# Four groups of transposes moved one granule or more later, and the post-norm variance put ahead of a vector product

## The diff under test

Four groups of transposes, with the copies that read them, change place: `mqT` from ahead of product gv to ahead of its second granule; `ffT10` from ahead of granule 1 of ffd0 to ahead of granule 3; `ryT0` from ahead of ret11 to ahead of its second granule; `bkT1` from ahead of the second granule of moba4 to behind moba4. The copy of `bkT1` on VectorE goes from between the probabilities of heads 1 and 2 to behind the unit moba4. In the post-norms the variance is computed before the product with the gains rather than after it. Besides, the norms' semaphores become two counted ones.

```diff
-            pe.wait_ge(sem("mq_unit"), 1)
-            for b in range(2):
-                turn_rows("mqT", MQ, b)
-            product("gv", (xTh, xTl))
+            def turn_mq():
+                pe.wait_ge(sem("mq_unit"), 1)
+                for b in range(2):
+                    turn_rows("mqT", MQ, b)
+
+            product("gv", (xTh, xTl), before={1: turn_mq})
...
-                    if q == 1:
+                    if q == 3:
                         ff_turned(10)
...
-            turn_ret(0)
-            product("ret11", (xTh, xTl))
+            product("ret11", (xTh, xTl), before={1: lambda: turn_ret(0)})
...
-            def turn_second():
-                turn_moba("bqT", BQ, "bq_rot", 1)
-                turn_moba("bkT", BK, "bk_rot", 1)
-
-            product("moba4", (xTh, xTl), before={1: turn_second})
+            product("moba4", (xTh, xTl), before={1: lambda: turn_moba("bqT", BQ, "bq_rot", 1)})
+            turn_moba("bkT", BK, "bk_rot", 1)
             for h in range(4):
                 turn_probs("bpT", h, bprob, "b_prob")
...
# ScalarE: the copies follow
-            unit("gv", rows("gv", lambda t: GV[:, t, :], "x0"))
+            unit("gv", mq_turned, rows("gv", lambda t: GV[:, t, :], "x0"))
...
-            split(G["ffd0"] + RING)
-            ff_high(10)
-            for g in range(G["ffd0"] + 1, GEND["ffd0"]):
+            for g in range(G["ffd0"], GEND["ffd0"]):
                 split(g + RING)
+                if g == G["ffd0"] + 2:
+                    ff_high(10)
...
-            ry_high(0)
-            unit("ret11", gate_rows(3), lambda: ry_high(1), lambda: gate_log_rows(3))
+            unit("ret11", lambda: ry_high(0), gate_rows(3), lambda: ry_high(1), lambda: gate_log_rows(3))
...
# VectorE (its ff_low and ry_low move like ff_high and ry_high)
+            def variance(p, t):
+
+                dve.wait_ge(sem(f"{p}_ss"), ss_count(p, 1, t))
+                nc.vector.scalar_tensor_tensor(out=S(f"{p}_var", t, t + 1), in0=S(f"{p}_ss", 2 * t, 2 * t + 1), scalar=EPS,
+                                               in1=S(f"{p}_ss", 2 * t + 1, 2 * t + 2), op0=ALU.add,
+                                               op1=ALU.add).then_inc(sem(f"{p}_var"), 1)
...
                 def go(t):
+                    variance(p, t)
                     gained(p, name, 1, k)((t,))
                     residual(p, name, after, (t,))
...
             moba_probs(0)
             moba_probs(1)
-            bk_turned(1)
             moba_probs(2)
             moba_probs(3)
             unit("moba4")
+            bk_turned(1)
             for h in (1, 3):
                 turned("bpT", h, bpT[:, h, :, :])
```

More of the change, by code:

```diff
@@ L196 @@
 AUX = plan_aux()
+NORMS = {key: n + 1 for n, key in enumerate(
+    ("mem", "x0", "mk", "mq", "go", "fq", "fk", "x1", "x2", "ro", "x3", "x4", "x5"))}
 CONST = {}
@@ L488, in power @@
             def power(key, n):
-                pool.wait_ge(sem(f"{key}_var"), 1)
+                pool.wait_ge(sem("norm_var"), NORMS[key])
                 nc.gpsimd.tensor_tensor(S(f"{key}_rstd", 0, n), S(f"{key}_var", 0, n),
-                                        K("minus_half").broadcast_to([P, n]), ALU.pow).then_inc(sem(f"{key}_rstd"), 1)
+                                        K("minus_half").broadcast_to([P, n]), ALU.pow).then_inc(sem("norm_rstd"), 1)
             def per_head(rows):
@@ L497, in times_head @@
             def times_head(rows, key):
-                pool.wait_ge(sem(f"{key}_rstd"), 1)
+                pool.wait_ge(sem("norm_rstd"), NORMS[key])
                 v = per_head(rows)
@@ L505, in head_norm @@
                 if before:
-                    pool.wait_ge(sem(before), 1)
+                    pool.wait_ge(sem("norm_var"), NORMS[before])
                 nc.gpsimd.tensor_tensor(sq[:, :, :], rows[:, :, :], rows[:, :, :], ALU.mult).then_inc(sem(f"{key}_sq"), 1)
@@ L518, in _ @@
             head_norm("mk", "mk", MK, None)
-            head_norm("mq", "mq", MQ, "mk_var")
+            head_norm("mq", "mq", MQ, "mk")
             wait_drained(pool, "gqk", 1)
@@ L534, in _ @@
                 wait_read(pool, "o", t)
-            pool.wait_ge(sem("mq_var"), 1)
+            pool.wait_ge(sem("norm_var"), NORMS["mq"])
             nc.gpsimd.tensor_tensor(sq[:, :, :], go[:, :, :], go[:, :, :], ALU.mult).then_inc(sem("go_sq"), 1)
@@ L541, in _ @@
             times_head(GG, "go").then_inc(sem("go_unit"), 1)
-            head_norm("fq", "fq", FQ, "go_var")
-            head_norm("fk", "fk", FK, "fq_var")
-            pool.wait_ge(sem("fk_var"), 1)
+            head_norm("fq", "fq", FQ, "go")
+            head_norm("fk", "fk", FK, "fq")
+            pool.wait_ge(sem("norm_var"), NORMS["fk"])
             for n in range(2):
@@ L1233, in go @@
                 def go():
-                    act.wait_ge(sem(f"{key}_rstd"), 1)
+                    act.wait_ge(sem("norm_rstd"), NORMS[key])
                     for t in range(2):
@@ L1338, in _, with mq_turned @@
             free(nc.scalar.activation(S("dec"), o[:, 0:8], ACT.Exp, scale=tau), "dec")
[L1339 to L1342, removed]
-            unit("gv", rows("gv", lambda t: GV[:, t, :], "x0"))
+            def mq_turned():
+                act.wait_ge(sem("q_gains"), 1)
+                for b in range(2):
+                    o = wait_aux(act, "mqT", b)
+                    free(nc.scalar.activation(mqT[:, 2 * b:2 * b + 2, :], o[:, :], ACT.Copy, scale=S("gmq_s")), "mqT", b)
+            unit("gv", mq_turned, rows("gv", lambda t: GV[:, t, :], "x0"))
             o = wait_aux(act, "gqT")
@@ L1347, in gg_rows @@
             def gg_rows():
-                act.wait_ge(sem("x0_rstd"), 1)
+                act.wait_ge(sem("norm_rstd"), NORMS["x0"])
                 for t in range(2):
@@ L1489, in ff_high @@
                     .then_inc(sem("ffT_hi"), 1)
-            act.wait_ge(sem("x1_rstd"), 1)
+            act.wait_ge(sem("norm_rstd"), NORMS["x1"])
             ff(0)
@@ L1552, in ret_rows @@
                     square(junk[:, 0:C], o[:, :], S("ro_ss", 2 * h + t, 2 * h + t + 1), aux_free[k], n)
-            act.wait_ge(sem("x2_rstd"), 1)
+            act.wait_ge(sem("norm_rstd"), NORMS["x2"])
             for h in range(4):
@@ L1619, in h_high @@
                             .then_inc(sem(f"h{m}T_hi"), 1)
-                act.wait_ge(sem(f"{xname}_rstd"), 1)
+                act.wait_ge(sem("norm_rstd"), NORMS[xname])
                 up(0)
@@ L1789, in power_in @@
                 nc.vector.tensor_scalar(S(f"{key}_var", 0, n), S(f"{key}_ss", 0, n), 1.0 / width, EPS, ALU.mult, ALU.add)\
-                    .then_inc(sem(f"{key}_var"), 1)
+                    .then_inc(sem("norm_var"), 1)
             def head_sums(key):
@@ L1837, in narrow @@
                 dve.wait_ge(sem("small_in"), 64)
-                dve.wait_ge(sem("x0_rstd"), 1)
+                dve.wait_ge(sem("norm_rstd"), NORMS["x0"])
                 for t in range(2):
@@ L2061, in _ @@
                     ff_low(n - 1, i)
-            split(G["ffd0"] + RING)
-            ff_low(10)
-            for g in range(G["ffd0"] + 1, GEND["ffd0"] - 1):
+            for g in range(G["ffd0"], GEND["ffd0"] - 1):
                 split(g + RING)
+                if g == G["ffd0"] + 2:
+                    ff_low(10)
             add_rows("ffd0", 0)()
@@ L2129, in _ @@
                     wait_read(dve, f"ro{h}", t)
-            nc.vector.tensor_scalar(S("ro_var"), S("ro_ss"), 1.0 / C, EPS, ALU.mult, ALU.add).then_inc(sem("ro_var"), 1)
+            nc.vector.tensor_scalar(S("ro_var"), S("ro_ss"), 1.0 / C, EPS, ALU.mult, ALU.add).then_inc(sem("norm_var"), 1)
             unit("ret9", lambda: log_sigmoid(rge[:, :, :], RG[:, 1, :, :], 14))
-            dve.wait_ge(sem("ro_rstd"), 1)
+            dve.wait_ge(sem("norm_rstd"), NORMS["ro"])
             ry_rows(0)
@@ L2135, in _ @@
             ry_rows(1)
-            ry_low(0)
             ry_rows(2)
-            unit("ret11", lambda: ry_low(1), lambda: log_sigmoid(rge[:, :, :], RG[:, 3, :, :], 16))
+            unit("ret11", lambda: ry_low(0), lambda: ry_low(1), lambda: log_sigmoid(rge[:, :, :], RG[:, 3, :, :], 16))
             ry_rows(3)
@@ L2156, in ygs @@
                 return ygr if p in ("p2", "p4") else yg
-            def residual(p, name, xname, tiles=(0, 1)):
[L2160 to L2164, removed]
+            def variance(p, t):
[3 more added lines that the diff above has]
+                                               op1=ALU.add).then_inc(sem(f"{p}_var"), 1)
+            def residual(p, name, xname, tiles=(0, 1)):
                 for t in tiles:
```

## The program it belongs to

```python
# first block
h = _rmsnorm(x, g_mix[l]); proj = h @ w_in[l]        # q, k, v, gates of three mixers
...
x = x + (jax.nn.silu(h2 @ w_ffn_gate[l]) * (h2 @ w_ffn_up[l])) @ w_ffn_down[l]
# second block, layers i = 0, 1
h = h + rms_norm(mixers[i % N_MIXERS](rms_norm(h, pre), w_in, w_out), post)
h = h + rms_norm(sq_relu_mlp(rms_norm(h, mpre), w_up, w_down), mpost)
# moba with one block of 256 keys
q, k, v = jnp.split(h @ w_in, 3, axis=-1)
q = partial_rope(q, pos) * (Dh ** -0.5); k = partial_rope(k, pos)
p = softmax(causal(q @ k.T)); o = p @ v
```

## Baseline

| what | value |
|---|---|
| median time (3 runs) | 1161.34 us (1160.67 to 1162.97) |
| span of the profiled execution | 1161.7 us |
| TensorE busy | 1141.8 us (98%) |
| VectorE, ScalarE, GpSimd busy | 656.5, 622.3, 179.8 us |
| TensorE's share of the chain that ended last | 94% |
| TensorE's wait for the exponentials ahead of `mqT`, for `RO` ahead of `ryT0` | 0.5 us, 0.3 us |
| last token tile: sum of squares over (ScalarE), product with the gains, variance, power (GpSimd), first residual | 1145.38, 1145.49 to 1146.18, 1146.10 to 1146.25, 1146.33 to 1146.88, from 1146.97 us (the tile before the last) |
| span from 905 us on: scores of heads 0 to 3, first granule of moba4, `bqT1` and `bkT1`, second granule, `bpT` | to 911.5, to 916.85, to 919.67, to 925.14, to 926.89 us |

### One profiled run, no edit

One profiled execution on the slowest core, in us unless ns is written; L12 is line 12 of the kernel. 1 busy time (PEld: TensorE's weight loads), 2 busy tenths in 40 slices (PEclk: granted clock), 3 DMA queues, 4 the chain that ended last, 5 costly groups with the idle time before them and its releaser, 6 DMA issues.

```text
span 1161.7 us, 14064 instructions
## 1 busy us (share of the span) xinstructions
PE 1141.8 (98%) x5312; PEld 944.6 (81%) x5312; DVE 656.5 (57%) x676; ACT 622.3 (54%) x783; POOL 179.8 (15%) x123
## 2 busy tenths in 40 slices
PE   6999999999999999999999999999999999999997
PEld 5878788888888878888778888888888888888886
DVE  4535377776665444595428566553465776645452
ACT  5545366564777653464478365553445545655331
POOL 1331520000244320000012102110005100211000
PEclk9889999999999999999999999999999999999999
DMA  9543344554564555555434546455545334544530
GB/s 348 181 145 143 126 157 154 191 190 146 186 219 174 208 182 205 182 213 215 145 122 161 206 164 225 176 181 186 206 171 214 114 140 163 212 177 171 192 116 36
DMA packets 30178, 204.57 MB, mean 176 GB/s; under 512 B 3568, under 2 KB 3728, under 8 KB 6320
## 3 DMA queue, kind: packets, MB, share of 16 engines
q1 hardware_dynamic: 28608, 198.75, 47.4%
q0 software_dynamic: 1520, 5.12, 1.4%
HBM read 202.81 MB, written 1.05 MB: 175 GB/s over the span
## 4 chain that ended last, share of the span: by engine, by line
PE 94%; issue 2%; DVE 1%; ACT 1%; DMA 1%; POOL 0%; SPq 0%; DVEq 0%; POOLq 0%; ACTq 0%
PE ps L646 85%; PE aux L718 3%; PE aux L1111 1%; PE aux L886 1%; ACT Wh L1218 1%; DMA raw<-in_wstream 1%; PE aux L872 1%; PE aux L772 1%; PE aux L1040 0%; DVE Wl L1722 0%; PE aux L991 0%; DVE RO L2114 0%; PE aux L1054 0%; PE aux L1051 0%; PE aux L1053 0%
## 5 line engine op out<-in xcount | busy, mean ns | idle before, releaser
L1722 DVE TENSOR_TENSOR Wl<-raw,Wh 128x2048 fp32r<-128x2048 f32 x186 | 431.2, 2324 | 341.6 <-ACT Wh L1218 341.2
L1218 ACT ACTIVATE Wh<-raw 128x2048 fp32r<-128x2048 f32 x186 | 353.6, 1907 | 277.5 <-PE ps L646 276.0
L646 PE MATMUL ps<-Wh,xTh 128*128 128x512 f32 x960 | 380.7, 397 | 0.0
L646 PE MATMUL ps<-Wh,xTl 128*128 128x512 f32 x960 | 375.2, 391 | 0.0
L646 PE MATMUL ps<-Wl,xTh 128*128 128x512 f32 x960 | 374.8, 390 | 0.0
L646 PEld LDWEIGHTS ps<-Wh,xTl 128*128 128x128 f32 x960 | 180.9, 188 | 38.3
L646 PEld LDWEIGHTS ps<-Wl,xTh 128*128 128x128 f32 x960 | 181.1, 189 | 36.8 <-issue 0.5
L646 PEld LDWEIGHTS ps<-Wh,xTh 128*128 128x128 f32 x960 | 181.0, 189 | 36.8 <-issue 0.8
L646 PE MATMUL ps<-Wh,hTh 128*128 128x512 f32 x256 | 100.1, 391 | 0.0
L646 PE MATMUL ps<-Wh,hTl 128*128 128x512 f32 x256 | 99.7, 389 | 0.0
L646 PE MATMUL ps<-Wl,hTh 128*128 128x512 f32 x256 | 99.6, 389 | 0.0
(11 more groups left out here) (338 smaller groups left out, 1291.5 us busy)
## 6 DMA issues: line engine op xcount, KB each, us to landing
raw<-in_wstream SPq DMA_DIRECT2D x186, 1024.0 KB, 4.7
grow<-in_post_gains POOLq DMA_DIRECT2D x4, 512.0 KB, 6.0
grow<-in_b_gate POOLq DMA_DIRECT2D x6, 256.0 KB, 3.6
mrows<-in_mem SPq DMA_DIRECT2D x2, 512.0 KB, 6.4
x<-in_x SPq DMA_DIRECT2D x1, 1024.0 KB, 14.2
out<-x SPq DMA_DIRECT2D x4, 256.0 KB, 2.0
rdm<-in_ret_decays POOLq DMA_DIRECT2D x1, 768.0 KB, 5.8
rtab<-in_ret_tables POOLq DMA_DIRECT2D x1, 512.0 KB, 4.2
```

The costliest lines, as they stand in the source:

```text
L646: mm = nc.tensor.matmul(ps[2 * pair + t][:, :], a[:, kt, t * P:(t + 1) * P], w[:, slot, j, :], start=(first and j == 0 and q == 0), stop=( ...
L1218: nc.scalar.activation(Wh[:, slot, 0:nk, :], raw[:, slot, 0:nk, :], ACT.Copy).then_inc(hi_ready, 1)
L1722: nc.vector.tensor_tensor(Wl[:, slot, 0:nk, :], raw[:, slot, 0:nk, :], Wh[:, slot, 0:nk, :].bitcast(F32), ALU.subtract).then_inc(lo_ready, 1)
```

## A guess before measuring

TensorE, busy 98% of the span, was taken to bound the kernel. The sum was 1161.3 - 3.1 + 4.4 = 1162.6 us, and some 2.5 us for a lowered clock made 1165.0 us, range 1162.0 to 1166.8.

## Measured

The kernel now needs 0.73% more time.

The changed kernel takes 1169.99 us (median of 4 runs, 1168.05 to 1171.6); the kernel before takes 1162.01 us in the same set of runs. The ratio is 1.0073, 95% interval 1.0058 to 1.0087: slower by 0.7%.

The account below looks back on a forecast made before the run.

Parts of the forecast that it names:

- TensorE bounds the kernel, and a new wait is paid in full: Whole kernel: TensorE is busy 98% of the span, so only its few waits can be won and new ones cost fully.
- The stall at moba4: Behind moba4: bank 2 comes free near 930.2 us, TensorE stands about 5.3 us, moba5 starts 4.4 us late.
- The half clock behind a pause: Start of moba5: a pause of 5 us probably lowers TensorE's granted clock, costing some 2.5 us more.
- The gains: Waits removed at the feed-forward, moba4, mqT (0.5 us) and ryT0, plus the kernel's end: together nearly 4 us won.
- The wait ahead of the last feed-forward transposes: Ahead of the last feed-forward transposes: TensorE's wait of 1.8 us is won.
- the last token tile: End of the kernel: GpSimd's power runs beside the product with the gains instead of behind it, winning about 0.5 us.
- a gain of 0.3 us only: Ahead of ryT0: TensorE's wait of 0.3 us is won.

## Looking back

### Why the prediction missed the size

The forecast was 1165.0 us, in a range of 1162.0 to 1166.8; measured were 1170.0 us. Its direction and most of its steps held, and one term was missing, a second stall.

- **TensorE bounds the kernel, and a new wait is paid in full.** Held: each stall taken out by itself lowered the time by its wait and the slow matmuls behind it, 7.8 and 6.4 us, and both together by 14.3 us (1.23% of 1162).
- **The stall at moba4, where the probabilities of heads 2 and 3 need the banks that hold the keys.** Held in mechanism and size. The forecast was a stand of 5.3 us, as the bank for head 2 comes free only after ScalarE's two row copies and split and VectorE's split; the trace has a wait of 4.98 us for that copy. With VectorE's copy alone moved ahead of the splits the wait was gone and the kernel took 1161.86 us.
- **The half clock behind a pause.** The forecast charged some 2.5 us behind moba4, taken from a granule of 24 matmuls that ran slow early in the kernel before; there a granule took 7.14 instead of 5.46 us and eight transposes 1.94 instead of 0.87, 2.75 us. The granted clock fell to 0.50 in the pause. The Trainium skill, page "TensorE: Matmul & The Clock Gate", section "What's actually happening", says the same: the array runs at one of two clocks, 1.2 GHz when it has been idle and 2.4 GHz when busy. The trace agrees, with 0.50 from 631 to 637 us and from 931 to 937 us, around the ends of the two pauses, and 1.00 from 938 to 942 us.
- **The gains.** Held. Forecast were nearly 4 us. The wait ahead of the last feed-forward transposes brought 2.0 us, mqT 0.65 us (1.35 less the 0.70 that the run was early before it), the last token tile 0.66 us: from the sum of squares to the first residual 1.59 us before, 0.93 after. With the keys' and the `ryT0` transposes and their copies put back on all engines, and the rest of the change kept, the kernel took 1156.78 us against 1160.45 before, 3.9 us less by the ratio.
- **What failed: `ryT0` (the transposes of the first retention head) stood in the sum as a gain of 0.3 us only.** The forecast took the wait ahead of ret11 off and did not follow the low part of ryT0 through VectorE's new order. That part goes behind the rows of head 2 and a split, 1.40 and 2.28 us, on an engine without a gap there, and in the kernel before it was over only 0.7 us ahead of the product that needs it. TensorE stood 3.5 us, and the next granule took 8.27 instead of 5.46 us: 6.3 us that the sum lacked. With that low part alone moved ahead of the rows of head 2 the wait was gone, and the kernel took 1163.16 us, 6.4 us less by the ratio. 1165.0 + 6.3 is 1171.3, against 1170.0 measured.

The main cause of the measured loss is the place of two VectorE instructions, not the moves of the transposes. The copy of the keys came behind two weight splits and the low part of ryT0 behind the rows of another head and one split. Moving these two forward, with TensorE and ScalarE as in the change, turned 0.73% slower into 0.50% faster, 1155.53 us.

### What to carry to other kernels

When a transpose moves later, follow its bank to the next use: the wait moves from the write to the read-out, and the copy that reads it must move to where that engine has nothing long in front of it, not to the same place in the program text. For each moved piece ask of the engine that drains it what stands ahead of it and how near the consumer already was; 0.7 us of slack under 3.7 us of work put ahead is a stall. On an engine that is busy 98% of the span a pause costs more than itself: behind the pauses of 3.5 and 5.0 us here the half clock took a further 1.9 to 2.8 us.

### What the runs showed of the hardware

- The price of a pause at the half clock isn't fixed. Behind the same wait of 3.5 us ahead of the retention's output product, 24 matmuls took 8.27 us in the changed kernel and 7.32 us with only VectorE's copy of the keys moved forward, against 5.46.
- The first 90 us differ from run to run, also where the order of work in them is the same, as it is in the changed kernel and the four made from it: 48 matmuls from about 64 us on took 13.86 us in the kernel before, 12.52 in the changed one, 13.92 with only the keys' copy moved forward, and 11.03 with only the low part of `ryT0`, with both, and with both groups put back. The granted clock of 60 to 70 us was, in the same order, 0.66, 0.83, 0.67 and 1.00. That is up to 2.9 us, as much as a group of the change is worth.
- Two row instructions on VectorE (128x512, two operands in on-chip memory and a scalar) took 3.55 us when the first began while GpSimd multiplied, and 1.42 us when GpSimd was done. Of the 3.55 us the first took 2.89, until 0.55 us after GpSimd's instruction was over, and the second 0.74. In the changed kernel, GpSimd's and VectorE's lines of the timeline:

```profile
611.33 3.48 POOL L582 TENSOR_TENSOR RG<-RG,rge 128x1024 f32<-128x1024 f32 x1 [9.93 <-ACT rge L1209]
...
612.47 3.55 DVE L2117 SCALAR_TENSOR_TENSOR RO<-RO,sc,RG 128x512 f32<-128x512 f32 x2
```

The Trainium skill, page "GPSIMD Engine Reference", section "1. Specifications", says that GpSimd shares its SBUF interfaces with VectorE and contends with instructions that have two SBUF inputs. The trace agrees, with 2.89 against 0.74 us; no run here took GpSimd's multiplication away. A split of VectorE, which has two such inputs too and began 1.06 us ahead of GpSimd's instruction, took its usual 2.29 us. The row instructions took as long in the kernel before (3.56 and 1.40 us), so this isn't the cause of the loss, but the delay stands ahead of the low part of `ryT0` in both kernels, 2.1 us by these numbers.
